# Stick-breaking attention: the later blocks' softplus is added on GpSimd and multiplied by ones once

## The diff under test

Per head GpSimd writes 640 columns into `total`: for key block 0 the sum of the later blocks for the queries from 128 on (384 columns), for key block 1 the sum of blocks 2 and 3 for the queries from 256 on (256 columns). GpSimd splits them into a high and a low part. TensorE multiplies the diagonal products and block 3 (for block 2) as before, and `full` by the sums: 7 products of two parts instead of 10. VectorE's low part waits until GpSimd has read the softplus.

```diff
@@ -1403,6 +1403,7 @@
             ("o", 2), ("o", 3))
 
 
+LATER = 5 * P
 UNITS = TB * GD_HEADS
 CHUNK_W = GD_HEADS * P
 
@@ -1470,6 +1471,9 @@
         self.soft_hi = k.scratch("sb_softplus_hi", [P, 2 * Z_COLS], 68480, F32R)
         self.prob = k.scratch("sb_weights", [P, 2 * Z_COLS], 68480)
         self.squares = k.scratch("head_squares", [P, 6, S], 78720)
+        self.later, self.later_lo, self.later_hi = (
+            [k.scratch(f"sb_later_{n}", [P, 2, LATER], at, dt) for at in places]
+            for n, places, dt in (("sum", (80768, 33664), F32), ("lo", (80768, 33664), F32R), ("hi", (85888, 41856), F32R)))
         self.o = k.scratch("sb_out", [P, SB_HEADS // 2, S], 91008)
         self.tail, self.full = (k.at(f"sb_minus_{n}", [P, P], k.sumsq_at + at, F32R)
                                 for n, at in (("tail", 0), ("ones", 512)))
@@ -1504,6 +1508,8 @@
         self.conv_ready, self.conv_silu = signal("conv_ready", 12), signal("conv_silu", 12)
         self.soft_hi_ready, self.soft_lo_ready = signal("sb_soft_hi", H), signal("sb_soft_lo", H)
         self.signs = signal("sb_signs", 2)
+        self.later_added, self.later_split, self.later_ready = (
+            signal("sb_later_added", 4 * H), signal("sb_later_hi", H), signal("sb_later", H))
         self.squared, self.summed, self.logged = signal("item_squared", 11), signal("item_summed", 11), signal("item_log", 11)
         self.rstd_ready, self.normed = signal("item_rstd", 11), signal("item_normed", 12)
         self.hi_ready, self.lo_ready = signal("mixed_hi", 4), signal("mixed_lo", 4)
@@ -1559,9 +1565,35 @@
         sp.dma_start(self.mem[:], self.memT.rearrange("(c p) s -> p c s", p=P)).then_inc(self.mem_landed.sem, 16)
         k.load(sp, self.g0 + SB_HEADS + 3)
 
+    def later_of(self, a, p):
+
+        return a[p // 2]
+
+    def pool_later(self, pool, h):
+
+        nc, (p, c) = self.k.nc, divmod(h, 2)
+        soft, added = self.head(self.soft, c), self.later_added
+        total, hi, lo = (self.later_of(a, p)[:, c, :] for a in (self.later, self.later_hi, self.later_lo))
+        one, two, three = (KEY_AT[c][b] - c * Z_COLS for b in (1, 2, 3))
+        pool.wait_ge(*self.soft_ready.at(5 * (h + 1)))
+        nc.gpsimd.tensor_copy(total[:, 3 * P:4 * P], soft[:, two:two + P]).then_inc(added.sem, 1)
+        nc.gpsimd.tensor_tensor(total[:, 4 * P:5 * P], soft[:, two + P:two + 2 * P], soft[:, three:three + P], ALU.add) \
+          .then_inc(added.sem, 1)
+        nc.gpsimd.tensor_copy(total[:, 0:P], soft[:, one:one + P]).then_inc(added.sem, 1)
+        pool.wait_ge(*added.at(4 * h + 2))
+        nc.gpsimd.tensor_tensor(total[:, P:3 * P], soft[:, one + P:one + 3 * P], total[:, 3 * P:5 * P], ALU.add) \
+          .then_inc(added.sem, 1)
+        pool.wait_ge(*added.at(4 * h + 4))
+        nc.gpsimd.tensor_copy(hi, total).then_inc(self.later_split.sem, 1)
+        pool.wait_ge(*self.later_split.at(h + 1))
+        nc.gpsimd.tensor_tensor(lo, total, hi.bitcast(F32), ALU.subtract).then_inc(self.later_ready.sem, 1)
+
     def gpsimd(self, pool):
         nc = self.k.nc
         for h in range(SB_HEADS):
+            if h % 2 == 0:
+                self.pool_later(pool, h)
+                self.pool_later(pool, h + 1)
             pool.wait_ge(*self.weights_ready.at(h + 1))
             for b in range(TB):
                 at = KEY_AT[h % 2][b]
@@ -1657,17 +1689,24 @@
                     mm.then_inc(self.half_done.sem, 1)
             mm.then_inc(self.z_ready.sem, 1)
 
-        def sums(p, c):
-            if p == 0 and c == 0:
+        def sums(p):
+            if p == 0:
                 pe.wait_ge(*self.signs.at(2))
-            pe.wait_ge(*self.soft_lo_ready.at(2 * p + c + 1))
-            for b in range(TB):
-                for j in range(b, TB):
+            for c in range(2):
+                pe.wait_ge(*self.soft_lo_ready.at(2 * p + c + 1))
+                for left, b, j in ((self.tail, 0, 0), (self.tail, 1, 1), (self.tail, 2, 2), (self.tail, 3, 3), (self.full, 2, 3)):
                     n, at = S - j * P, KEY_AT[c][j]
                     to = KEY_AT[c][b] + (j - b) * P
                     for part in (self.soft_hi, self.soft_lo):
-                        mm = nc.tensor.matmul(sc[:, to:to + n], (self.tail if j == b else self.full)[:],
-                                              part[:, at:at + n], start=False, stop=True, skip_group_check=True)
+                        nc.tensor.matmul(sc[:, to:to + n], left[:], part[:, at:at + n], start=False, stop=True,
+                                         skip_group_check=True)
+            for c in range(2):
+                pe.wait_ge(*self.later_ready.at(2 * p + c + 1))
+                for b, at, n in ((0, 0, 3 * P), (1, 3 * P, 2 * P)):
+                    to = KEY_AT[c][b] + P
+                    for part in (self.later_hi, self.later_lo):
+                        mm = nc.tensor.matmul(sc[:, to:to + n], self.full[:], self.later_of(part, p)[:, c, at:at + n],
+                                              start=False, stop=True, skip_group_check=True)
             return mm
 
         def values(p):
@@ -1731,8 +1770,7 @@
                 slab(0, 0, 8).then_inc(k.slab_used, 1)
             else:
                 slab(2 * p, 0, 16).then_inc(k.slab_used, 1)
-            sums(p, 0)
-            sums(p, 1).then_inc(self.sums_ready.sem, 1)
+            sums(p).then_inc(self.sums_ready.sem, 1)
             if p == 0:
                 pe.wait_ge(*g.g_ready.at(1))
                 nc.tensor.matmul(ps[:, 2, 0:UNITS], k.c("cumul", 0, P), g.g[:], start=True, stop=True)
@@ -2123,6 +2161,7 @@
                     nc.vector.tensor_tensor(d, d, k.c("strict"), ALU.mult).then_inc(self.soft_ready.sem, 1)
             for c in range(2):
                 dve.wait_ge(*self.soft_hi_ready.at(2 * p + c + 1))
+                dve.wait_ge(*self.later_added.at(4 * (2 * p + c + 1)))
                 nc.vector.tensor_tensor(self.head(self.soft_lo, c), self.head(soft, c),
                                         self.head(self.soft_hi, c).bitcast(F32), ALU.subtract) \
                   .then_inc(self.soft_lo_ready.sem, 1)
```

## The computation

```python
def stick_breaking_attention(q, k, v):
    """A[t,s] = sigmoid(z_ts) * prod_{s<j<t} (1 - sigmoid(z_tj)),  z = q.k / sqrt(Dh)."""
    for blk in range(S // SB_BLOCK):          # SB_BLOCK = 128
        ...
        z = jnp.einsum('bhtd,bhsd->bhts', qb, kb, preferred_element_type=F32) * scale
        causal = s_idx < t_idx
        log_beta = jax.nn.log_sigmoid(z)
        log_1m_beta = jnp.where(causal, log_beta - z, 0.0)
        between = lax.cumsum(log_1m_beta, axis=3, reverse=True) - log_1m_beta
        a = jnp.where(causal, jnp.exp(log_beta + between), 0.0)
        outs.append(jnp.einsum('bhts,bhsd->bhtd', a.astype(v.dtype), vb))
```

## The kernel as it stood

| | |
|---|---|
| median of 3 runs | 3160.0 us (3158.74 to 3163.01) |
| profiled execution | 3161.43 us, its span 3159.7 us |
| mean granted TensorE clock | 0.998 of full speed |
| PE busy | 3127.2 us (99%) |
| DVE (VectorE) busy | 1660.9 us (53%) |
| ACT (ScalarE) busy | 1361.8 us (43%) |
| POOL (GpSimd) busy | 187.7 us (6%) |
| chain that ended last | PE 92%, DVE 5%, ACT 2%, issue 1% |

### Its profile

How to read it: one execution, slowest core, us unless ns; L and a number is a source line. 1 busy time by engine, 2 the same in 40 slices (tenths; PEclk the granted TensorE clock), 3 DMA queues, 4 the chain that set the end, 5 groups by cost and what they waited for, 6 DMA issues and landing times.

```text
span 3159.7 us, 39638 instructions
## 1 busy us (share of the span) xinstructions
PE 3127.2 (99%) x16862; PEld 2565.6 (81%) x16862; DVE 1660.9 (53%) x2255; ACT 1361.8 (43%) x1755; POOL 187.7 (6%) x222
## 2 busy tenths in 40 slices
PE   9999999999999999999999999999999999999999
PEld 7888887888788888888888788788888886788767
DVE  5443348854544433444337856554434558564684
ACT  5222338654432223222236754432223657554673
POOL 0000001300000000000000210000000004100050
PEclk9999999999999999999999999999999999999999
DMA  4222221132122223222221113122223221132202
GB/s 175 100 89 92 100 80 67 42 107 94 57 104 94 85 100 107 96 94 91 96 94 67 54 55 123 64 93 94 95 91 111 80 94 41 62 105 89 85 30 85
DMA packets 49519, 275.05 MB, mean 87 GB/s; under 512 B 5312, under 2 KB 8896, under 8 KB 26304
## 3 DMA queue, kind: packets, MB, share of 16 engines
q1 hardware_dynamic: 49344, 272.53, 24.7%
HBM read 270.41 MB, written 2.10 MB: 86 GB/s over the span
## 4 chain that ended last, share of the span: by engine, by line
PE 92%; DVE 5%; ACT 2%; issue 1%; DMA 0%; SPq 0%; POOL 0%; DVEq 0%; ACTq 0%; POOLq 0%
PE banks L348 81%; PE banks L1669 1%; PE banks L2598 1%; PE banks L2639 1%; ACT weights L2979 1%; DVE weights L3027 1%; PE banks L1827 1%; PE banks L1705 1%; PE banks L1684 1%; PE banks L1654 0%; PE banks L1840 0%; DVE weights_turned L3048 0%; PE banks L3294 0%; PE banks L466 0%; DVE slab_lo L323 0%
## 5 line engine op out<-in xcount | busy, mean ns | idle before, releaser
L348 PE MATMUL banks<-x_hi,slab_hi 128*128 128x512 f32 x2560 | 1006.2, 393 | 2.6 <-DVE x_lo L435 1.5
L348 PE MATMUL banks<-x_hi,slab_lo 128*128 128x512 f32 x2560 | 996.7, 389 | 0.0
L348 PE MATMUL banks<-x_lo,slab_hi 128*128 128x512 f32 x2560 | 996.4, 389 | 0.0
L316 ACT ACTIVATE slab_hi<-slab_raw 128x2048 fp32r<-128x2048 f32 (+2 forms) x274 | 479.7, 1751 | 890.1 <-PE banks L348 888.5
L323 DVE TENSOR_TENSOR slab_lo<-slab_raw,slab_hi 128x2048 fp32r<-128x2048 f32 (+2 forms) x270 | 563.5, 2087 | 412.8 <-ACT slab_hi L316 412.6
L348 PEld LDWEIGHTS banks<-x_hi,slab_hi 128*128 128x128 f32 x2560 | 480.5, 188 | 111.0 <-issue 8.9
L348 PEld LDWEIGHTS banks<-x_lo,slab_hi 128*128 128x128 f32 x2560 | 480.6, 188 | 101.4 <-issue 2.9
L348 PEld LDWEIGHTS banks<-x_hi,slab_lo 128*128 128x128 f32 x2560 | 480.5, 188 | 100.9
L348 PE MATMUL banks<-hidden_hi,slab_hi 128*128 128x512 f32 x704 | 273.9, 389 | 0.0
L348 PE MATMUL banks<-hidden_lo,slab_hi 128*128 128x512 f32 x704 | 273.9, 389 | 0.0
L348 PE MATMUL banks<-hidden_hi,slab_lo 128*128 128x512 f32 x704 | 273.9, 389 | 0.0
(11 more groups left out here) (402 smaller groups left out, 4086.1 us busy)
## 6 DMA issues: line engine op xcount, KB each, us to landing
slab_raw<-slabs SPq DMA_DIRECT2D x195, 1024.0 KB, 4.8
slab_raw<-slabs SPq DMA_DIRECT2D x64, 704.0 KB, 4.1
slab_raw<-slabs SPq DMA_DIRECT2D x16, 640.0 KB, 3.9
h<-xT SPq DMA_DIRECT2D x8, 256.0 KB, 5.7
memory<-memT SPq DMA_DIRECT2D x2, 1024.0 KB, 6.1
out<-h SPq DMA_DIRECT2D x7, 256.0 KB, 4.9
constants<-con SPq DMA_DIRECT2D x1, 1412.5 KB, 10.3
slab_raw<-slabs SPq DMA_DIRECT2D x4, 256.0 KB, 4.8
```

The lines of the kernel that those rows point to most:

```text
L316: self.nc.scalar.activation(self.wh[:, g % self.HIGHS, 0:w], self.raw[:, g % self.RAWS, 0:w], ACT.Copy).then_inc(self.hi_ready, 1)
L348: mm = self.nc.tensor.matmul(out, left[a], right[c], start=start and n == 0, stop=stop and n == 2)
```

## Measured

Slower: a run takes 1.0% more time than it did.

The changed kernel took 3194.5 us (median of 5 runs, 3189.48 to 3196.7) against 3162.57 us of the kernel before (5 runs): ratio 1.0101, 95% interval 1.009 to 1.0112. It is slower by about 32 us, two and a half times the 13 us forecast.

A forecast was written before the change was run, and what follows sets the result against it. TensorE was taken to bound the kernel, with VectorE's delayed queue on its path. Net losses of 3.1 + 3 x 1.6 = 8 us per layer, 16 for two, minus 3 for overlaps, gave 3173 us, range 3160 to 3188.

The forecast's parts named there:

- TensorE's saving: Six of twenty matmuls per head removed from TensorE's gapless stretch: about 0.55 us a head, 8.8 us for two layers.
- The delay in VectorE's queue: VectorE waits for GpSimd's reads and is slowed beside it, so its queue, on TensorE's path, runs 4 us late.
- the first pair: First pair of a layer: TensorE waits for the copy of v behind the low parts; 4.2 us lost, 1.1 regained.
- Other pairs: Other three pairs of a layer: evacuation ends near 495, TensorE's next slab needs it about 493.5; net loss 1.5 to 2 us each.
- 16 us for two: Sum of the net pair losses: 3.1 + 3 x 1.6 = 8 us per layer, 16 us for two layers.
- overlaps that I overrate: Final deduction of 3 us from the two layers' 16 us, giving 3173 us.
- The prediction's own way to the other side: GpSimd and VectorE overlap freely, no delay passes the slack, most of 8.8 us kept: 3153 us; faster by over 0.2% 0.1.

## Afterwards

### Why the prediction had the direction right and the size wrong

**Main cause.** The change puts GpSimd into a stretch where VectorE already runs operation after operation on two SBUF tensors, and the two engines take turns there: VectorE's low part of one head takes 2.86 us instead of 1.46, and then VectorE stands idle for 1.60 us until GpSimd has read the second head. Everything that TensorE needs next (the copy of v, the second low part, the evacuated banks) comes late by the sum. TensorE, idle for 32.5 us in the span before, is idle for 60.0 us after, and its clock falls behind some of the gaps. With GpSimd's operations left out and only TensorE's shorter sums kept, the kernel took 3150.8 us, 10.4 us less than before; with the whole change 3194.5 us. With only GpSimd's subtraction for the low part left out (2.2 us per head in the trace) it took 3170.4 us.

**TensorE's saving: right, a little low.** The prediction took 8.8 us; the shorter sums alone gave 10.4 us, 1.31 us per pair in the timeline.

**The delay in VectorE's queue and the first pair: right.** The prediction expected 4 us of delay in VectorE's queue. From the start of the second head's masks to the end of its low part VectorE takes 8.0 us in the second pair (487.17 to 495.14) where it took 3.7 before (482.61 to 486.35). For the first pair it forecast 4.2 us of lost time, since the copy of v stands behind the low parts in that queue. The trace shows TensorE's waits of 4.71 and 4.37 us in the two layers (9.1 in sum), and with the copy put ahead of the low parts these waits vanish and the kernel takes 3181.0 us.

**Other pairs: right in sum, half right in place.** It forecast a net loss of 1.5 to 2 us for each, all at the evacuation that must be done before TensorE's next slab. The gaps of the first layer are 2.68, 2.92 and 3.26 us; less 1.31 us each that is 1.4, 1.6 and 2.0 us. But a third to a half of it, and in the third pair all, is a wait for the low parts, at the start or in the middle of the sums, which the prediction had not priced at all; that the third pair's size came out right is luck. For the layer the gaps less the saving make 13.6 - 5.2 = 8.4 us, where 8 was forecast.

**What failed: the sum priced a gap at its own length, and then took 3 us off.** The sum ended "16 us for two, minus 3 for overlaps that I overrate: 3173 us", with no term for the clock and no row behind the 3. The two profiled executions are 28.0 us apart. TensorE's added idle time less the saving is 27.5 - 10.5 = 17 us of it, which confirms the 16 and leaves nothing to take off. The other 11 us are slower work: without 10.5 us of matmuls TensorE is busy for 3127.7 us, against 3127.2 us before. So 13 us were forecast, and 3 for the overlaps, 1 for the gaps and 11 for slower work make the 28. Most of the slower work is the clock. It is 0.50 from 533 to 539 us, right behind a gap of 1.92 us, and behind the gap of 4.71 us the matmuls of 512 columns start 0.43 us apart instead of 0.23. Summed over the span, half clock costs 13.6 us after and 5.1 us before, 8.5 us more; the 2.5 us that are left aren't explained. The median execution is another 5 us longer than the profiled one, and slower in clock too: 0.993 against 0.995, while 0.998 was the clock before, so that by the mean clock alone it loses 0.005 of 3190 us, about 16 us. The Trainium skill, "TensorE: Matmul & The Clock Gate", section "What's actually happening", says that the clock is halved when the engine was idle and released when it has been busy again; the two gaps named agree, but a gap of 2.61 us with GpSimd's operations alone left the clock at 1.00. The clock should have been a term of the sum, and the prediction has it neither there nor in its range.

**The rivals.** The prediction's own way to the other side, that GpSimd and VectorE overlap freely and most of the saving is kept, falls by the turns and by the time. That VectorE loses its time only because it must wait until GpSimd has read the softplus falls: with a buffer of its own for the low part in the first two pairs of each layer, and no wait there, the kernel took 3192.4 us, and TensorE waited 4.28 us for GpSimd's result instead. That it is the order of GpSimd's work falls too, but for a few us: with both heads' sums ahead of both splits it took 3188.9 us, with 16.8 us of waits for GpSimd's low part. That the hindering alone does it falls as well: GpSimd's operations on unrelated data, added to the kernel before so that nobody waits for them, cost 12.5 us, and the clock stays at 0.998. Together with the saving of 10.4 us that would be 2 us more than before, not 32 (roughly, since TensorE's longer sums leave more slack there). So it takes both: the turns, and results that TensorE and VectorE need.

**Open.** Why one gap is followed by half clock and another isn't, and 2.5 us of the slower work. How the loss divides between GpSimd's own durations and the turns wasn't separated; no run had the waits without the turns.

### What to carry to other kernels

Before moving work to an idle GpSimd, look at what VectorE does in those same microseconds: if those are operations on two SBUF tensors, add the two engines' durations into one queue and compare that queue, not GpSimd's share of the span (6% here), with the time until TensorE needs the results. On a TensorE that is 99% busy, price a new gap at its length plus a stretch at half clock behind it: here 11 us of slower work, most of it by the clock, came with 27.5 us of gaps. And a wait that is removed is worth only what the next result in the same queue allows.

### What the runs showed that I had not expected

- The clock did not fall by the length of the gap alone. After 1.92 us of idle time it stood at 0.50 for over 6 us although TensorE had work all along; after 2.61 us (GpSimd's operations alone) it stayed at 1.00, and that kernel's mean clock was 0.998 as before; after 2.72 us at the same place (with the sums first) it was 0.82 and 0.84 in the two stretches of 5 us from 450.
- The two engines' turns are long in proportion to the smaller operation: GpSimd's copy of 128 columns, 0.29 us by itself, took 1.49 to 1.57 us behind a low part of VectorE, and 2.35 us behind the low part of a slab.
- Fewer gaps can cost as much: with the sums first, TensorE's idle time was 3189.5 - 3135.5 = 54.0 us, 6 less than with the change as it is, but its busy time was 7.8 us longer, at a mean clock of 0.992. Part of that is chance: that profiled execution is the slowest of its four, and the changed kernel's is the fastest of its five.
